# Which weight units of a decoder layer are multiplied raw in fp32, and which are split in two

**Profiler page.** One profiled execution on the slowest core, in us unless ns is written; L12 is line 12 of the kernel. 1 busy time (PEld: TensorE's weight loads), 2 busy tenths in 40 slices (PEclk: granted clock), 3 DMA queues, 4 the chain that ended last, 5 costly groups with the idle time before them and its releaser, 6 DMA issues.

```text
span 325.5 us, 4524 instructions; the slowest of 8 cores (321.4 to 325.5 us)
## 1 busy us (share of the span) xinstructions
PE 287.8 (88%) x1731; PEld 218.7 (67%) x1731; DVE 201.2 (62%) x328; ACT 177.9 (55%) x285; POOL 84.8 (26%) x66
## 2 busy tenths in 40 slices
PE   0679799999979999798898988799999999999880
PEld 0568688998879976477677988355465658555540
DVE  0097553956693125655624038998898899883585
ACT  2583625161770143457445157977979798661451
POOL 0053000899992008000910000103053321200000
PEclk9979899999999999789999999999999999999997
DMA  6998462719155057917503496989999999999301
GB/s 181 304 268 256 131 182 78 219 47 257 31 161 197 2 118 215 303 45 186 162 2 129 131 352 209 345 231 315 335 299 323 313 315 280 339 287 339 146 2 32
DMA packets 46979, 65.63 MB, mean 202 GB/s; under 512 B 1873, under 2 KB 26841, under 8 KB 46957
## 3 DMA queue, kind: packets, MB, share of 16 engines
q1 hardware_dynamic: 45679, 63.33, 62.8%
q10 hardware_dynamic: 1278, 2.01, 3.1%
HBM read 65.04 MB, written 0.29 MB: 201 GB/s over the span
## 4 chain that ended last, share of the span: by engine, by line
PE 71%; DVE 12%; ACT 6%; issue 6%; DMA 3%; ACTq 0%; DVEq 0%
PE bank L764 45%; DVE w_lo L545 4%; PE bank L836 4%; PE bank L876 3%; PE bank L883 3%; ACT w_hi L1044 3%; DMA vec_rows<-in_norm_ple 3%; PE bank L884 3%; PE bank L990 2%; PE bank L660 2%; PE bank L718 2%; PE bank L700 1%; PE bank L925 1%; PE bank L699 1%; DVE stat L1340 1%
## 5 line engine op out<-in xcount | busy, mean ns | idle before, releaser
L764 PE MATMUL bank<-w_hi,h_parts 128*128 128x256 f32 (+2 forms) x368 | 65.6, 280 | 1.0 <-DVE keys L1377 1.0
L764 PE MATMUL bank<-h_parts,w_hi 128*128 128x512 f32 x160 | 55.3, 429 | 4.1 <-DVE w_lo L545 2.4
L545 DVE TENSOR_TENSOR w_lo<-raw_ring,w_hi 128x2048 fp32r<-128x2048 f32 (+1 forms) x18 | 41.5, 2304 | 27.3 <-ACT w_hi L1044 27.2
L764 PEld LDWEIGHTS bank<-w_hi,h_parts 128*128 128x128 f32 (+1 forms) x368 | 51.9, 173 | 3.5 <-issue 3.0
L764 PE MATMUL bank<-w_lo,h_parts 128*128 128x256 f32 (+2 forms) x184 | 49.8, 274 | 0.0
L764 PEld LDWEIGHTS bank<-h_parts,w_hi 128*128 128x128 f32 x160 | 30.9, 204 | 12.1 <-issue 3.8
L1044 ACT ACTIVATE w_hi<-raw_ring 128x2048 fp32r<-128x2048 f32 x18 | 34.4, 1911 | 0.0
L764 PE MATMUL bank<-h_parts,w_lo 128*128 128x512 f32 x80 | 33.1, 414 | 0.0
L1744 POOL TENSOR_TENSOR conv_y<-conv_y 128x128 f32<-128x128 f32 x11 | 18.5, 1683 | 55.4 <-DVE conv_y L1395 55.4
L764 PEld LDWEIGHTS bank<-w_lo,h_parts 128*128 128x128 f32 (+1 forms) x184 | 31.7, 172 | 0.0
L1738 POOL TENSOR_TENSOR bias<-bias,b_keys 66x512 f32<-66x512 f32 x12 | 18.0, 1532 | 46.7 <-DMA bias<-bias_table 24.9
(11 more groups left out here) (234 smaller groups left out, 587.2 us busy)
## 6 DMA issues: line engine op xcount, KB each, us to landing
raw_ring<-in_w_in SPq DMA_DIRECT2D x10, 1024.0 KB, 6.1
raw_more<-in_w_up SPq DMA_DIRECT2D x8, 1024.0 KB, 8.0
raw_late<-in_w_up SPq DMA_DIRECT2D x6, 1024.0 KB, 7.0
raw_ring<-in_w_up SPq DMA_DIRECT2D x6, 1024.0 KB, 10.1
raw_more<-in_w_down SPq DMA_DIRECT2D x4, 1024.0 KB, 14.9
raw_ring<-in_w_in SPq DMA_DIRECT2D x6, 512.0 KB, 6.7
raw_ring<-in_w_out SPq DMA_DIRECT2D x3, 1024.0 KB, 7.1
raw_ring<-in_w_down SPq DMA_DIRECT2D x3, 1024.0 KB, 16.2
```

The lines of the kernel that those rows point to most:

```text
L545: eng.tensor_tensor(lo_of(u)[:, cols], raw_of(u)[:, cols], hi_of(u)[:, cols].bitcast(F32), ALU.subtract).then_inc(done, 1)
L764: mm = pe.matmul(dst, *((x, w) if weights_move else (w, x)), start=first and n == 0, stop=last and n == 2)
```

**Timings so far.**

- time, median of 3 runs: 327.07 us (326.23 to 327.25)
- the profiled execution's own time: 327.32 us
- span of its slowest core (core 5): 325.5 us; the eight cores 321.4 to 325.5 us
- TensorE matmul busy: 287.8 us (88%)
- VectorE busy: 201.2 us (62%)
- ScalarE busy: 177.9 us (55%)
- HBM read: 65.04 MB, 201 GB/s over the span
- `w_lo` subtractions of 128x2048 out of `raw_ring`: 18, mean 2304 ns
- `w_hi` copies of 128x2048 out of `raw_ring`: 18, mean 1911 ns
- median time from issue to landing of a unit, `raw_ring`: 6.1 us for `w_in`, 10.1 for `w_up`, 16.2 for `w_down`

**Computes.**

```python
x = x + mix @ w_out[i]                                   # mixers: windowed attention, HGRN2, MoBA
h = rms_norm(x, norm_ffn[i])
u = causal_dwconv(h @ w_up[i], conv_w[i], conv_b[i])     # w_up 1024 x 5632, conv width 3
ug, uv = jnp.split(u, 2, axis=-1)
x = x + (jax.nn.silu(ug) * uv) @ w_down[i]               # w_down 2816 x 1024
gate = jax.nn.sigmoid(rms_norm(x, norm_ple[i]) @ w_pg[i])  # w_pg 1024 x 1024
x = x + gate * (p[i].astype(x.dtype) @ w_pe[i])          # w_pe 256 x 1024
return rms_norm(x, norm_final)
```

**Change tried.**

`WHOLE` is drawn differently. Before it held units 23, 28, 33, 38 (up), 43, 46, 49 (down), 52, 53 and 56 (gate). After it holds 22, 26, 30, 34, 38 (up) and 56 (gate). The other units of down and gate are split. The gate's first two units now need the split tokens of columns 0 to 511 (`ple_x`, blocks 0 to 3), so ScalarE's `start_ple(0)` and VectorE's `rest_of_ple(0)` are added at the gate's first unit, and the waits count them. ScalarE's load of the sigmoid's table moves from behind `square_y(1)` to that place.

```diff
-WHOLE = tuple(range(UP + 4, PE_UNIT - 2, 5)) + (DOWN + 1, DOWN + 4, DOWN + 7, PG, PG + 1, PG_END)
+WHOLE = tuple(range(UP + 3, PE_UNIT - 2, 4)) + (PG_END,)
...
                     wait_lo(pe, u)
-                    pe.wait_ge(ple_lo, 1)
+                    pe.wait_ge(ple_lo, 1 + k0 // DOWN_ROWS)
...
                 if u == PG:
+                    start_ple(0)
                     square_y(0)
+                    act.preload_act_table(ACT.Sigmoid)
             start_ple(1)
             square_y(1)
-            act.preload_act_table(ACT.Sigmoid)
...
             def rest_of_ple(c):
 
                 blocks = slice(4 * c, 4 * c + 4)
-                dve.wait_ge(ple_hi, 1)
+                dve.wait_ge(ple_hi, c + 1)
...
+                if u == PG:
+                    rest_of_ple(0)
                 if u == N_UNITS - 1:
                     rest_of_ple(1)
```

**Predicted.** TensorE and the DMA queues were taken as both full from 220 to 304 us. Of TensorE's 5.5 us saving about 1.0 would reach the end: 327.07 less 1.0 gives 326.1 us, range 324.0 to 329.0.

**After the run.** The edit cost 1.3% of the run time.

The changed kernel takes 332.26 us (330.97 to 332.51), the kernel before 327.16 us in the same comparison. The ratio is 1.0128, with a 95% interval of 1.0092 to 1.0164: slower by 1.3%. The forecast was 326.1 us.

A forecast was written before the change was run, and what follows sets the result against it.

The forecast's parts named there:

- TensorE has 5.5 us less to do, and about 1.0 us of it reaches the end: Up, down and gate: TensorE loses 5.5 us of work; the last unit's subtraction starts at 308.9, not 309.93, leaving about 1.0.
- the transfer of the last unit would then set the end: Kernel's tail: the last unit's transfer releases ScalarE's copy at 306.98; it ends at 308.9, when the subtraction can start.
- With the 2.3 us saved in up the five subtractions just about fit: VectorE, 270 to 300 us: five late subtractions, 11.4 us, fit 7.2 us idle plus 2.3 us saved in up.
- The price of a subtraction: VectorE: each subtraction takes 2.28 us, five of them late 11.4 us.
- The subtractions end 2 to 3 us later, and the time is 329 us: Down's last two units: VectorE falls behind, the last sum follows, 329 us; chance of slower by over 0.3% was 0.23.
- no limit: ScalarE between 270 and 300 us: 13.3 us idle for 9.6 us of copies, so it does not hold the kernel back.
- The fifth raw unit of up costs 0.65 us: TensorE in up: a raw unit takes 3.43 us against 2.78 split, so one more raw unit costs 0.65 us.

**Why the prediction was wrong.**

**What happened.** The kernel became 1.3% slower (332.26 us against 327.16) because splitting five more weight units at the end gave VectorE more than it could do there. Each split unit costs VectorE a subtraction of 2.28 us. Between 270 and 300 us VectorE had been busy 22.8 us and was now busy 29.8 of 30, TensorE fell from 30.0 to 24.2 us busy because it waited for those subtractions, and down's last sum started 3.5 us later on the slowest core (311.14 us against 307.63). On the way there VectorE waited for ScalarE as well, which stood in its own queue behind the gate's tokens. With three of the five new subtractions cut to a sixteenth, and nothing else changed, the mean span of the cores fell by 2.0 us, of the 4.4 that the whole change had added. With ScalarE's copy of the gate's second unit moved ahead of those tokens besides, 0.6 us of the 4.4 were left.

**"TensorE has 5.5 us less to do, and about 1.0 us of it reaches the end": the saving was there, and none of it arrived.** Each down unit's products took 3.43 us raw and take 1.87 split, as priced. TensorE's busy time fell by 3.8 us between the two slowest cores, with 1.7 us of half speed at the raw gate unit counted in it (5.31 us for 3.62). On the average of the cores it fell by 3.0 us, or 3.9 without that half speed, so part of the 5.5 us did not show there, and why was not traced. The forecast held that the transfer of the last unit would then set the end. It did not: the last unit's high part was done at 309.87 us and its subtraction started at 313.44, behind down's last sum. The saving was used up before, as 7.5 us of waits for VectorE between 265 and 310 us.

**"With the 2.3 us saved in up the five subtractions just about fit": this step failed.** The forecast set five subtractions, 11.4 us, against 7.2 us that VectorE had idle between 270 and 300 us and one subtraction saved in up, 9.5 us in all. Taken at its word that sum was already 1.9 us short, and it was read as fitting. Besides, the 2.3 us were never there: up runs at the pace of TensorE, which before and with only up changed was busy all of the 84 us from 220 on, so a subtraction less makes VectorE wait there and not arrive earlier. Its subtraction of the unit ahead of down started at 265.4 us before and at 265.8 in the changed kernel, on the average of the cores, and the first one in up had already started 0.4 us later. That leaves 11.4 - 7.2 = 4.2 us too much. Down's last subtraction started 4.8 us later on the average of the cores, at 306.3 us against 301.5. That the two are so close is in part luck, for the wait for ScalarE, 1.80 us, is in the second and not in the first. Before, 4.0 of the 7.2 us of idle time also lay behind a transfer, as the start of one wait of 5.4 us, and could not be filled with work that is due earlier. Here are ScalarE and VectorE at down's last two units on the slowest core, first before and then the last one after:

```profile
299.49 1.91 ACT L1044 ACTIVATE w_hi<-raw_spare 128x2048 fp32r<-128x2048 f32 x1 [7.23 <-DMA raw_spare<-in_w_down]
301.43 2.29 DVE L545 TENSOR_TENSOR w_lo<-raw_spare,w_hi 128x2048 fp32r<-128x2048 f32 x1 [5.44 <-ACT w_hi L1044]
303.64 1.22 DVE L545 TENSOR_TENSOR w_lo<-raw_late,w_hi 128x1024 fp32r<-128x1024 f32 x1
```

```profile
307.43 1.22 DVE L545 TENSOR_TENSOR w_lo<-raw_spare,w_hi 128x1024 fp32r<-128x1024 f32 x1
```

The price of a subtraction was right, 2.28 us, and the room for it was not. The Trainium skill, "VectorE: DVE Perf Modes", in its section on the TRN2 errata, gives (N + 151)/0.96 ns for an fp32 tensor_tensor add; for 2048 columns that is 2291 ns, and the 2.28 us of this trace's subtractions agree.

**"The subtractions end 2 to 3 us later, and the time is 329 us": named as the way to the other side, at too low a price.** It happened: down's last sum came 3.5 us later on the slowest core and 4.3 on the average, and the time was 3 us above that 329. One reason is ScalarE, which the forecast called no limit because it had 13.3 us idle for 9.6 us of copies. The sum was right, and the order of ScalarE's work was not read. The change puts the copy of the gate's tokens, a sum of squares and a table load of 1.28 us ahead of the high part of the gate's second unit. The tokens come from VectorE, so ScalarE stood 2.92 us idle, started that high part only at 301.07 us, and VectorE waited 1.80 us for it. With that high part put ahead of the tokens the mean span fell by 1.4 us. With that and the three short subtractions together the time was 1.0025 of before (0.9986 to 1.0063).

**The other reason is the granted clock at the raw gate unit, which the forecast did not have.** In four of eight cores of the changed kernel TensorE was granted half speed there, 1.2 GHz of 2.4, and in none before. The unit's products took 5.3 us and not 3.6, and VectorE took up the gate's first result 1.3 us later after down's last sum, 8.7 us behind its start and not 7.4. The slowest core is one of the four: 4.8 us of longer span are 3.5 us of late down and 1.3 us of this. TensorE's timeline at that unit, slowest core, first before and then changed:

```profile
310.16 3.62 PE L990 MATMUL bank<-raw_more,ple_h 128*64 128x512 f32 x8 [0.61 <-DVE ple_h L1422]
```

```profile
313.68 5.31 PE L990 MATMUL bank<-raw_more,ple_h 128*64 128x512 f32 x8 [0.61 <-DVE ple_h L1423]
```

**"The fifth raw unit of up costs 0.65 us": right.** With only up's raw units changed down's last sum started 0.6 us later, and the kernel took 1.0030 of before (0.9996 to 1.0064). The mean span grew by 1.3 us, though. Half speed at the gate in four of its eight cores would make up the other half, but rests on one profiled execution.

**How the parts share the loss**, by mean span over the kernel before: up 1.3 us; down's three units another 2.3; the gate's two units another 0.8, 4.4 us in all. Added to up's change without down's, the gate's units cost 1.2. The half speed at the raw gate unit is spread over these parts, as it fell on different numbers of cores.

**What to carry to other kernels.**

When a form of work is traded between engines, sum each engine's busy time in the stretch where the work lands, not over the span, and take an idle us as room only if it lies before the work is due. Idle time gained in a stretch that another engine paces does not carry over to the next. Where an engine's program is in order, look at what a new wait is put in front of: here one high part behind a wait for tokens kept VectorE idle for 1.80 us.

**What the runs showed of the hardware that was not expected.**

The granted clock at the raw gate unit differs between cores that did the same before. Two cores of the changed kernel, first core 0 and then core 3, in the same two windows (after the window and its length comes TensorE's busy time; the granted clock is the third number from the end):

```profile
311.00:314.00 3.00, 0.89 (x7) 0.50 (x6) 2.09 (x4) 0.25 (x1) 0.00 (x0) 1.00 0.00 0
314.00:317.00 3.00, 3.00 (x8) 0.84 (x7) 2.86 (x7) 0.78 (x3) 0.00 (x0) 1.00 0.00 0
```

```profile
311.00:314.00 3.00, 0.89 (x6) 0.52 (x6) 2.27 (x4) 0.44 (x2) 0.00 (x0) 1.00 0.00 0
314.00:317.00 3.00, 3.00 (x5) 0.92 (x4) 2.83 (x8) 0.60 (x2) 0.00 (x0) 0.51 0.00 0
```

The unit starts near the end of the first window, at 313.86 us on core 0 and 313.68 on core 3. TensorE was busy 0.89 us of that window on both; one kept 2.4 GHz and the other ran the unit at about 1.2. Ahead of the raw unit every kernel has the same two short waits of TensorE, 1.5 us for down's sum and 0.6 us for the gate's tokens. The unit ran slow in 0 of 8 cores in the profiled execution of before, in 4 with up changed alone, 1 with down split, 7 with the gate split, 4 in the whole change, and 6, 3 and 3 in the three edits of it. With up changed alone TensorE was busy without a gap from 220 to 304 us, and still four cores fell, so the gaps that the change makes in down are not needed for it. What decides it stays open.

A raw unit's plain fp32 products stand in the trace as eight records of 512 columns, 0.43 us apart (3.43 in all), though the kernel issues four; fp32r products of 512 columns are 0.23 us apart. So a raw unit costs TensorE 3.43 / 2.78 = 1.23 times the twelve split products of up, but 1.8 times the eight split products of down (1.87 us), which take both parts of the tokens at once. Which units should stay raw is thus not the same question in up and in down, for TensorE; for VectorE it is 2.28 us in both.
